# Hybrid trunk kernel, last phase: four output slots in dead token columns, units reaching into the joining levels, diagonal blocks cut by corners

## What was changed

- Slots 39, 40, 41 and 43 no longer use the ring. They lie in the columns of `xn_hi`, `xn_lo` (loaded as `xn_raw`, over `xn_lo`) of tokens that no later unit reads. Slot 42 takes ring place 3 when slot 35 is done. Slot 39 (two DMAs) is issued ahead of the DMA `inverse` of the last head; slots 40 to 43 when the second joining product is done, then `x_own` and `fg_row`.
- In the last head the units are spread anew (`FILL_LAST`): 48 of their matmuls, the last two units, stand in the six joining steps, where the 48 output matmuls stood. Between the links stand 144 output matmuls (6 each), behind the chain 48.
- ScalarE rounds slots 36 to 38 in phases d0 to d2, 39 after `m_carried` of head 4, and 40 to 43 between the last unit's copy and `m_first`. The sigmoid of head 4's `m_first` stands behind the next unit's copy.
- VectorE makes the quarters of slots 36 and 37 before `masked_back`, one quarter in each of the joining gaps, and 18 in the chain (three in even chunks and none in the last; two in chunks 1, 3, 5).
- `cut_blocks`, in all six heads: four products 32x256, one on each group of 32 partitions, into two halves, and one sum 128x128. The mask and its three GpSimd instructions go.

```diff
+ROOM = {FIRST_OUT + 3: 0, FIRST_OUT + 4: 1, FIRST_OUT + 5: 2, FIRST_OUT + 7: 3}
+
+
+def place_of(slot):
+
+    return RING + ROOM[slot] if slot in ROOM else (FIRST_OUT - 1 if slot == FIRST_OUT + 6 else slot) % RING
...
-FILL_LAST = dict([("vt", 20), ("d0", 50), ("d1", 62), ("d2", 84)])
+FILL_LAST = dict([("vt", 20), ("d0", 50), ("d1", 50), ("d2", 48)]
+                 + [(f"{s}{l}", 8) for l in range(BLOCK_LEVEL, LEVELS) for s in ("b", "t")])
...
                 kind, n = SLOTS[s]
-                place = s % RING
-                if s >= RING:
+                place = place_of(s)
+                if s in ROOM:
+                    sp.wait_ge(S["unit_done"], unit_of(MK, MH - 1, 2 * ROOM[s] + 1) + 1)
+                elif s == FIRST_OUT + 6:
+                    sp.wait_ge(S["unit_done"], last_unit(FIRST_OUT - 1))
+                elif s >= RING:
                     sp.wait_ge(S["unit_done"], last_unit(s - RING))
...
-                while nxt[0] < FIRST_OUT + RING and last_unit(nxt[0] - RING) <= units:
+                while nxt[0] < FIRST_OUT + 3 and last_unit(nxt[0] - RING) <= units:
                     load(nxt[0])
...
                 loads(cum["d1"][1] if h else last_unit(4))
+                if h == GH - 1:
+                    load(FIRST_OUT + 3)
                 sp.wait_ge(S["g_binv"], h + 1)
...
                     cut_out(h + 1)
-            loads(ALL_UNITS)
-
-            for s in range(FIRST_OUT + RING, FIRST_OUT + RING + 2):
+            sp.wait_ge(S["g_a"], ABOVE * (GH - 1) + 2)
+            for s in range(FIRST_OUT + 4, len(SLOTS)):
                 load(s)
...
             sp.dma_start(fg_row[:, :], final_g.partition_broadcast(P)).then_inc(S["o_loaded"], 16)
-            for s in range(FIRST_OUT + RING + 2, len(SLOTS)):
-                load(s)
             sp.wait_ge(S["o_last"], 1)
...
-            def m_first(h):
+            def m_first(h, units):
...
                 act.activation(mdm[:, :], ps[:, m_bank(h), 2 * P:3 * P], ACT.Exp).then_inc(S["m_exp"], 1)
+                if h == GH - 2:
+                    advance(min(st[0] + 1, units))
                 act.wait_ge(S["unit_out"], unit_of(*MO[h // 2], 0) + 1)
...
                     act.activation(own[:, O_XZ:O_XZ + XW], own[:, O_XZ:O_XZ + XW], ACT.Silu).then_inc(S["x_silu"], 1)
+                    split_hi(FIRST_OUT)
                 advance(cum["d0"][1])
                 if h:
-                    m_first(h - 1)
+                    m_first(h - 1, cum["d1"][1])
+                if h == GH - 1:
+                    advance(min(st[0] + 1, cum["d1"][1]))
+                    split_hi(FIRST_OUT + 1)
                 advance(cum["d1"][1])
...
                     turned_hi(1)
+                    split_hi(FIRST_OUT + 2)
                 if h % 2 == 0:
...
                 if h == GH - 1:
-                    split_hi(LATE - 1)
+                    split_hi(FIRST_OUT + 3)
                 advance(cum["t4"][1])
...
                 if h == GH - 1:
+                    advance(ALL_UNITS)
+                    split_hi(LATE)
                     z_gate(h)
-                    split_hi(LATE)
+                    split_hi(LATE + 1)
                     turned_hi(2)
-                    split_hi(LATE + 1)
-                    m_first(h)
+                    split_hi(LATE + 2)
+                    split_hi(LATE + 3)
+                    m_first(h, ALL_UNITS)
                     turned_hi(3)
-                    split_hi(LATE + 2)
                     m_carried(h)
-                    split_hi(LATE + 3)
                     m_square(h)
...
-            OUT_SPLIT = (LATE, LATE, LATE + 1, LATE + 2, LATE + 2, LATE + 3, LATE + 4, LATE + 4)
-
             def out_quarter(h, c):
...
                 if h == GH - 1:
-                    lo_quarters(QUARTERS * OUT_SPLIT[c], 1)
+                    lo_quarters(QUARTERS * len(SLOTS), 1)
...
+                if cum is None:
+                    lo_quarters(QUARTERS * len(SLOTS), most)
+                    return
                 lo_quarters(QUARTERS * cut_slots(cum[step][1]), most)
...
                     dve.wait_ge(S["g_m"], ABOVE * (h - 1) + 1)
-                masked = raw[:, 1, LEAD:].rearrange("p (c t) -> p c t", c=NC) if h else masked_0[:, :, :]
-                chain.done(dve.tensor_tensor(masked, ex[:, :, :], each(block_mask[:, :, :].rearrange("p g i -> p (g i)"), NC),
-                                             ALU.mult))
-                dve.tensor_reduce(by_rows[:, :, :], masked.rearrange("p c (g i) -> p c i g", g=BLOCKS),
-                                  AX.X, ALU.add).then_inc(S["g_cut"], 1)
+                masked = (raw[:, 1, LEAD:LEAD + 2 * NC * BLOCK] if h else masked_0[:, 0:2, :].rearrange("p a b -> p (a b)"))\
+                    .rearrange("p (c two i) -> p c two i", c=NC, two=2)
+                for q in range(4):
+                    at = slice(32 * q, 32 * q + 32)
+                    ins = dve.tensor_tensor(masked[at, :, :, :], ex[at, :, at].rearrange("p c (two i) -> p c two i", two=2),
+                                            half_of[at, :].unsqueeze(1).unsqueeze(3).broadcast_to([32, NC, 2, BLOCK]), ALU.mult)
+                chain.done(ins)
+                dve.tensor_tensor(by_rows[:, :, :], masked[:, :, 0, :], masked[:, :, 1, :], ALU.add).then_inc(S["g_cut"], 1)
...
                     query(h + 1)
-                spare(cum, "vt", "d1", 4 * (h % 2))
+                if h < GH - 1:
+                    spare(cum, "vt", "d1", 4 * (h % 2))
                 if h == GH - 1:
...
                     dve.tensor_tensor(ox_z, ox_z, own[:, O_XQ:O_XQ + XW], ALU.mult).then_inc(S["mixed"], 1)
+                    lo_quarters(QUARTERS * FIRST_OUT + 3)
                 inverted(h)
+                if h == GH - 1:
+                    lo_quarters(QUARTERS * FIRST_OUT + 6)
                 next_keys(h)
-                spare(cum, "d1", "d2", 0)
                 if h == GH - 1:
-                    split_lo(FIRST_OUT)
+                    split_lo(FIRST_OUT + 1)
+                else:
+                    spare(cum, "d1", "d2", 0)
                 masked_back(h)
...
-                spare(cum, "d2", "b4", 4)
+                if h == GH - 1:
+                    cum = None
+                spare(cum, "d2", "b4", 4 if cum else 1)
                 dve.wait_ge(S["g_a"], ABOVE * h + 1)
...
                                          op0=ALU.mult, op1=ALU.add).then_inc(S["g_x"], 1)
-                spare(cum, "b4", "t4", 3)
+                spare(cum, "b4", "t4", 3 if cum else 1)
                 dve.wait_ge(S["g_b"], (ABOVE - 1) * h + 1)
...
                                                  in1=vc[:, c, :], op0=ALU.mult, op1=ALU.add).then_inc(S["g_r"], 1)
-                    spare(cum, past, f"y{c}", 1)
+                    if h + 1 < GH:
+                        spare(cum, past, f"y{c}", 1)
                     out_quarter(h, c)
...
                         .then_inc(S["g_z"], 1)
-                    spare(cum, past, f"s{c}", 1)
+                    if h + 1 < GH:
+                        spare(cum, past, f"s{c}", 1)
                     out_quarter(h, c)
...
                         ins.then_inc(S["g_s"], 1)
-                    spare(cum, past, f"r{c + 1}" if c < OWN else "end", 1)
-                    out_quarter(h, c)
+                    if h + 1 < GH:
+                        spare(cum, past, f"r{c + 1}" if c < OWN else "end", 1)
+                    if c not in (1, 3, 5):
+                        out_quarter(h, c)
                     chain_pair(h, 3 * (c - 5) + 3 if c >= 5 else NC)
...
             CHAIN_STEPS = [f"{s}{c}" for c in range(NC) for s in ("r", "y", "s")]
-            IN_LEVELS = 2 * UNIT
-            IN_CHAIN = 2 * UNIT + 3 * 6 * TERMS
+            IN_LEVELS = 0
+            IN_CHAIN = 4 * UNIT + 2 * UNIT
```

More of the change, by code:

```diff
@@ L141, in split_after @@
     out, last = {}, 0
-    for s in range(RING, FIRST_OUT + RING - 1):
+    for s in range(RING, FIRST_OUT):
         final = (units[s] or [len(UNITS)])[0] - 1
@@ L147, in split_after @@
         early = [i for i in fit if ends[i] <= needed]
-        last = len(UNITS) - 5 + 2 * (s - FIRST_OUT) if s > FIRST_OUT else early[-1] if early else fit[0] if fit else final
+        last = early[-1] if early else fit[0] if fit else final
         out.setdefault(last, []).append(s)
@@ L153, in loaded @@
 def loaded(slot):
-    return 16 * sum(loads_of(*SLOTS[s]) for s in range(slot % RING, slot + 1, RING))
+    return 16 * sum(loads_of(*SLOTS[s]) for s in range(slot + 1) if place_of(s) == place_of(slot))
 def unit_of(kind, n, part):
@@ L316, in build @@
         xn_hi = sb("xn_hi", [P, KT, SEQ], F32R)
+        xn_raw = sb("xn_raw", [P, KT, SEQ], offset=place[0])
         xn_lo = sb("xn_lo", [P, KT, SEQ], F32R)
@@ L420, in build @@
         S = {n: sem(n) for n in names}
-        w_loaded = [sem(f"w_loaded{s}") for s in range(RING)]
+        w_loaded = [sem(f"w_loaded{s}") for s in range(RING + len(ROOM))]
         w_hi_done = sem("w_hi_done")
```

(24 more changed lines are left out.)

16 lines of the change are left out of this document (7 added, 9 removed).

## The computation

```python
hn = rms_norm(x, norm_g)                       # 1024 tokens x 1024
proj = hn @ w_in                               # columns of three head groups
qkv = silu(conv4(g_q, g_k, g_v))               # gated DeltaNet, 6 heads of 128
def step(s, inp):                              # one chunk after the other
    q_c, w_c, u_c, a_c, k_c, gl_c = inp        # w, u: triangular solves of a chunk
    v_new = u_c - w_c @ s
    o = q_c @ s + a_c @ v_new
    s = s * gl_c + k_c.T @ v_new
o_gdn = rms_norm(o) * silu(g_z)
h_ml  = rms_norm(mlstm(m_q, m_k, m_v, m_i, m_f) * sigmoid(m_o)) * silu(m_z)   # 6 heads
o_mem = softmax(x_q @ mem_k.T) @ mem_v * silu(x_z)                            # 4 heads
h = x + concat(o_gdn, h_ml, o_mem) @ w_out     # 2048 x 1024
out = rms_norm(h, final_norm_g)
```

## Baseline

| what | us |
|---|---|
| median of three runs (570.17 to 573.53) | 571.71 |
| the profiled execution, its own time | 568.92 |
| its slowest core (core 2), first to last instruction | 567.0 |
| its fastest core (core 1) | 560.1 |
| core 2: PE busy | 546.4 (96%) |
| PE weight loads | 497.8 (88%) |
| VectorE busy | 389.9 (69%) |
| ScalarE busy | 309.8 (55%) |
| GpSimd busy | 45.0 (8%) |

### One profiled run, no edit

The page is one execution under the profiler, slowest core; times in us unless marked ns, Lnnn a source line. Parts: engine busy times, 40 slices in busy tenths (PEclk is TensorE's granted clock), DMA queues, the critical chain, the costliest instruction groups (busy, mean ns, idle before and its releaser), DMA issues.

```text
span 567.0 us, 11983 instructions; the slowest of 8 cores (560.1 to 567.0 us)
## 1 busy us (share of the span) xinstructions
PE 546.4 (96%) x4883; PEld 497.8 (88%) x4883; DVE 389.9 (69%) x987; ACT 309.8 (55%) x646; POOL 45.0 (8%) x76
## 2 busy tenths in 40 slices
PE   7899999999999999999999999999999999998984
PEld 3568899988999889998899988999989999997974
DVE  5876699629357797468864868637899459466784
ACT  5858754445564448534566534658184573455432
POOL 6411100000000001000010100101000010000001
PEclk9999999999999999999999999999999999996889
DMA  8942154813503435003230261400536102522721
GB/s 211 273 122 75 66 145 148 213 42 87 139 1 110 123 83 152 2 1 85 75 84 2 76 159 46 115 1 4 156 83 190 36 1 80 163 76 76 224 73 37
DMA packets 75576, 54.40 MB, mean 96 GB/s; under 512 B 16561, under 2 KB 73728, under 8 KB 75522
## 3 DMA queue, kind: packets, MB, share of 16 engines
q1 hardware_dynamic: 73298, 53.28, 33.5%
q10 hardware_dynamic: 2224, 0.36, 0.4%
HBM read 52.32 MB, written 1.31 MB: 95 GB/s over the span
## 4 chain that ended last, share of the span: by engine, by line
PE 84%; DVE 6%; DMA 3%; ACT 3%; issue 2%; POOL 1%; SPq 0%; POOLq 0%; ACTq 0%; DVEq 0%
PE ps L1607 34%; PE ps L1601 26%; PE ps L1906 2%; DVE w_lo L1057 2%; DMA w_raw<-in_w_in 2%; PE ps L2027 2%; PE ps L2040 2%; PE ps L1622 2%; PE ps L1758 2%; PE ps L2021 2%; PE ps L2013 1%; PE ps L2006 1%; PE ps L1737 1%; PE ps L1770 1%; PE ps L1748 1%
## 5 line engine op out<-in xcount | busy, mean ns | idle before, releaser
L1607 PE MATMUL ps<-w_hi,xn_hi 128*128 128x256 f32 x512 | 152.4, 298 | 0.0
L1607 PE MATMUL ps<-w_lo,xn_hi 128*128 128x256 f32 x512 | 148.1, 289 | 0.0
L1607 PE MATMUL ps<-w_hi,xn_lo 128*128 128x256 f32 x512 | 147.9, 289 | 0.0
L1057 DVE TENSOR_TENSOR w_lo<-w_raw,w_hi 128x512 fp32r<-128x512 f32 x172 | 111.4, 681 | 9.2 <-ACT w_hi L737 9.0
L1607 PEld LDWEIGHTS ps<-w_hi,xn_hi 128*128 128x128 f32 x512 | 97.6, 191 | 1.2 <-DVE w_lo L1057 0.5
L1607 PEld LDWEIGHTS ps<-w_hi,xn_lo 128*128 128x128 f32 x512 | 97.4, 190 | 0.6
L1607 PEld LDWEIGHTS ps<-w_lo,xn_hi 128*128 128x128 f32 x512 | 97.7, 191 | 0.3
L1601 PE MATMUL ps<-xn_hi,w_hi 128*128 128x512 f32 (+1 forms) x240 | 90.0, 375 | 0.0
L1601 PE MATMUL ps<-xn_hi,w_lo 128*128 128x512 f32 (+1 forms) x240 | 89.5, 373 | 0.0
L1601 PE MATMUL ps<-xn_lo,w_hi 128*128 128x512 f32 (+1 forms) x240 | 89.5, 373 | 0.0
L737 ACT ACTIVATE w_hi<-w_raw 128x2048 fp32r<-128x2048 f32 (+1 forms) x44 | 82.3, 1876 | 11.1 <-DMA w_raw<-in_w_out 5.8
(11 more groups left out here) (330 smaller groups left out, 1044.4 us busy)
## 6 DMA issues: line engine op xcount, KB each, us to landing
w_raw<-in_w_in SPq DMA_DIRECT2D x19, 1024.0 KB, 5.9
w_raw<-in_w_in SPq DMA_DIRECT2D x24, 512.0 KB, 5.7
x_in<-in_x SPq DMA_DIRECT2D x8, 512.0 KB, 8.1
w_raw<-in_w_mem_kv SPq DMA_DIRECT2D x4, 1024.0 KB, 7.7
w_raw<-in_w_out SPq DMA_DIRECT2D x8, 512.0 KB, 4.6
w_raw<-in_w_out SPq DMA_DIRECT2D x4, 640.0 KB, 4.9
x_in<-in_mem SPq DMA_DIRECT2D x2, 512.0 KB, 6.9
w_raw<-in_w_out SPq DMA_DIRECT2D x4, 256.0 KB, 5.0
```

Of the source, the lines that this page charges most:

```text
L1057: ins = dve.tensor_tensor(low, w_raw[at], w_hi[at].bitcast(F32), ALU.subtract)
L1607: return pe.matmul(dst, (xh, xh, xl)[term][:, k, :], (wh, wl, wh)[term][:, k, :], start=(j == 0), stop=(j == UNIT - 1))
```

## A guess before measuring

Bound: TensorE full until the last head's first joining product, then waits for VectorE. -7.0 + 0.6 - 0.4 = -6.8 us, and 1.3 less for the clock's second fall (547 to 552 us): 571.7 becomes 563.6 us; range 559.5 to 568.5.

## On the chip

Change in run time: -1.1%.

The changed kernel takes 565.87 us, the median of four runs (563.35 to 573.57), beside 571.44 for the kernel before. The ratio of the two is 0.9888, 95% interval 0.9842 to 0.9934: 6.4 us faster. The interval of the ratio is 2.6 us wide to each side. The forecast was 563.6 us, range 559.5 to 568.5. Runs in which one die ran at a lower mean clock (0.96 in one of these four, down to 0.82 in single runs of other kernels) are left out of all ratios. The profiled execution took 563.72 us.

The account below looks back on a forecast made before the run.

Parts of the forecast that it names:

- The first joining product 7.0 us earlier: Last head: 48 unit matmuls moved behind it (5.8), two L1622 pairs (0.4) and the `vx` wait (0.8) make it 7.0 us earlier.
- The joining steps 0.6 longer: First joining product to first link: pairs add 0.4, the last unit's later state 0.1, and waits of 2.0 become 2.1.
- the first fall of the clock: Core 2's clock at 0.51 from 514 to 528 us, in the last head; the forecast left it as it was.
- The third rival: Half clock in the now full steps and chain: 565.9 us if 14 us long, 579.4 if 41; chance 0.05 for the long one.
- The chain 0.4 shorter: Last head's links: 40 more matmuls in idle time; waits of 1.6 (`w_lo`) and 0.4 (`rhs`) go, against 1.6 for crowded links.
- Slot 39 inside the slack: Loading slot 39 ahead of the inverse may land the inverse 2.3 us later, less than the slack of 2.8; costs nothing.
- Behind the chain nothing: After the last link: 48 matmuls in place of 42, 0.7 us more, covered by the latency of the `mx_lo` wait.
- `cut_blocks` hidden: The new cut saves about 1 us a head, hidden since TensorE is full in heads 1 to 4; worth nothing.
- The chain took its matmuls: Rival said the chain doesn't take the 40 matmuls: 23 links each 0.13 longer, 3.0 us, 566.6 us; chance 0.13.
- The inverse was late: Rival: two slow DMA landings, 5.6 us over, pass the slack by 2.8 ahead of the first joining product, 566.4; chance 0.08.
- density: Rival: the denser chain lowers the clock by itself, 2.8 us per tenth, 569.8 us at two tenths; chance 0.02.
- The limiter named in the prediction: Takes a die to 13/16 clock under dense matmuls on three cores; would cost the chain 5.8 us (569.4); not adopted.

Follow-up runs that it names:

- e10: e6 with TensorE's order of before (units end ahead of the joining steps, 48 output products in them, 102 in the chain); 562.97 us, 0.9902 to the kernel before.
- e6: The changed kernel with the edits of e5 and e1 together; 557.60 us, 0.9775 to the kernel before.
- e3: The changed kernel with TensorE's order of before, the slots keeping their new places and early loads; 566.20 us, 0.9905 to the kernel before.
- e4: The changed kernel with slot 39 loaded behind the two DMAs of the inverse; 564.14 us, 0.9860 to the kernel before.
- e5: The changed kernel with slots 42 and 43 in each other's places and 43's rounding behind `m_first` and `turned_hi(3)`; 562.04 us, 0.9842 to the kernel before.
- e1: The changed kernel without VectorE quarters in the last two joining gaps, the two moved into the chain; 562.38 us, 0.9832 to the kernel before.

## Review

### Why the prediction was right, point by point

**The first joining product 7.0 us earlier: right.** The average over the cores moved by 7.8. The order alone is worth 6.0 of it (e10 against e6; e3 against the change gives 5.1), where 5.8 + 0.4 stood in the sum. The wait for `vx` is gone from all cores, 0.8. The rest, 1.0, is not traced. Equal code differs by up to 2.3 here, so the terms below 1 us are neither borne out nor refuted.

**The joining steps 0.6 longer: the waits right, the size wrong, and this is the term that failed.** The waits came nearly as worked out (second `xx` 0.4 for 0.8, `even` gone, last `xx` 1.6 for 1.3; `mstate` grew from 0.4 to 0.6). At full clock the steps took 16.8 us on cores of e4 and e5, 1.1 more than the 15.7. But I had left the first fall of the clock as it was, the slowest core's affair. The third rival named what came, a fall behind b6's wait, and put 565.9 us to it, inside the range and without a chance of its own. In kind it was right; that the median is 565.87 is luck, since it reckoned with 14 us at half clock and 7 lost, and 6.8 us came on seven cores and 10.2 on one. In the steps that is 18.7 - 16.8 = 1.9 us more, with the first links 2.5 (e5), and it eats the 1.3 that the end of the second fall gave back. Without it the sum was good: 47.4 + 0.6 - 0.4 = 47.6 us from the first joining product to the last output matmul were forecast, and cores without a fall or a wait for `mdm` took 47.7 (core 1 of e4) and 47.1 (core 1 of e5).

**The chain 0.4 shorter: right in sum, wrong in its parts.** The ledger's 0.35 mixes in half clock on both sides; core 1, without it, took 25.0 us before and 24.5 in e4. The free room was there: e10 and e6 differ by 42 output matmuls, 5.0 us of work, in 0.4 us of chain. The wait for `w_lo` went in all kernels with the new places. Of the two waits for `rhs` none went whole. The 1.6 us that I set against it for crowded links are about 1.7 on core 1, which had no fall before: 1.6 of `w_lo` and 0.2 of `rhs` went in e6, and the chain is only 0.1 us shorter (25.04 and 24.92; e6 has two more quarters in it). What I did not see was the wait for `mdm`: I named what is behind a waiting SyncE, but not that ScalarE's rounding of slot 43 waits for a DMA and has `m_first` behind it. It cost 0.6 us on one core of the profile and up to 4.5 in e4.

**Slot 39 inside the slack: right in effect, wrong by margin.** The inverse took 1 to 3 us longer, as the full queue said. On two cores the slack of 2.8 was used up, since the three quarters ahead of the inversion also waited for ScalarE's `w_hi` (1.1 us on core 4). TensorE lost 0.4 us at most.

**Behind the chain nothing: the matmuls right (6.35 for 6.65), the end wrong by 0.85 us**, which goes with the instruction packet.

**`cut_blocks` hidden: not refuted.** It saves VectorE 1.15 us a head, where 1 was taken; whether all of it hides lies within chance. Its length in instructions was not thought of.

**Rivals.** The chain took its matmuls. The inverse was late by about the slack. The clock fell behind a wait and not by density: the stretch of 515 to 520 us in e1 is full, 5.00 of 5.00 us, and has 1.00. The limiter named in the prediction shows in none of the profiled executions: from 120 to 400 us all eight cores have 1.00 in each.

Faster by 6.4 us, where 8.1 stood: 1.7 less, which lies inside the interval of 2.6. The ledger is finer. Forecast were -6.8 us a core, it has -5.5: the start gave 0.8 more, the steps took 1.5 more, what lies behind the chain gave 0.3 more, the end took 0.85. So the sum came out near partly because the start's surplus stood against the end.

### What to carry to other kernels

Where an engine's idle gap of 1 to 2 us stands between full stretches, price it with the clock that may fall behind it: two VectorE instructions of 0.68 us in the wrong gap cost 4.4 us (e6 against e5), where the whole change gave 6.4. When a rounding waits for a DMA, list what is queued behind it on that engine; the load that can come last belongs behind the work that others wait for. Take the landmarks of all cores, not of the slowest: which core is slowest changes from run to run, while steps and chain at full clock agree within 0.1 us on all cores of e6. And hold a shift of a start against what equal code shows, 2.3 us here.

### What the runs showed of the hardware

- At the wait of 1.6 us ahead of full work the granted clock fell to half for 6.8 us on most cores (core 0: 0.66 and 0.65 over 10 us), on 8 of 8 cores with the change and 7 of 8 in e5 and in e3, but on 3 of 8 in e4. The price of 6.8 us at half clock was 2.5 us a core (e5). With the wait at 0.3 us (e1, e6) it fell on 1 of 16. Why it fell on few cores in e4 is open.
- With one more fetched packet of instructions at the program's end (17 for 16) the span was 0.85 us longer, on all cores of all kernels that had it (7.8 to 7.9 us behind the last matmul, 6.9 to 7.2 without).
- A DMA of 64 KB behind 1 MB in the same queue took 3.0 to 5.5 us until the DMA that waits for it could be issued, in place of 1.9 to 2.9; put ahead of the 1 MB again (e4), 1.9 to 2.1.
